# A hybrid layer with 64 streamed experts: the down weights move from SyncE's DMA queue to GpSimd's

## The chip, the cores and the metric

The kernel runs on one core of a Trainium2 chip. The metric is device time in microseconds (us) of one execution; less is better. A profiled execution also has a span, which reaches from the first to the last instruction of the program.

## What is computed

One layer on two groups of 128 tokens (prompt and sample), width 1024, in float32. A modulation from a conditioning vector, three token mixers, an output projection and a layer norm come first; then a mixture of 64 experts, of which each token takes eight, and one shared expert:

```python
scores = sigmoid(h @ w_router)
idx = top_k(scores + b_router, 8)
gate = 2.5 * scores[idx] / sum(scores[idx])          # zero for the other experts
hid = silu(h @ w_exp_gate[e]) * (h @ w_exp_up[e])    # 1024 -> 256, for every expert e
routed = sum over e of (hid * gate[e]) @ w_exp_down[e]   # 256 -> 1024
x = layer_norm(ALPHA * x + g2 * (routed + shared(h)))
```

An expert has a gate matrix and an up matrix of 1 MiB each and a down matrix of 1 MiB. All 64 are fetched from HBM once: 192 MiB.

## The kernel before

The engines' programs are written out by hand and meet at semaphores. The mixers come first (up to about 400 us), then the router ranks the experts by the number of tokens that chose them, and then the experts are worked off in an order set by that ranking.

A **load** is one expert's weights; there are 62 of them in a fixed order of 28 **sets** (`SET_LOADS`): two sets of one load each whose experts are known beforehand (experts 0 and 1, `FIXED`), then five times the pattern 2, 2, 4, 1, and then 2, 4, 2, 4, 1, 2. A set always fills the 128 columns of TensorE, with one, two or four experts side by side. The last two experts follow in a loop at the end (`late`).

Gate and up weights of a load lie together in one of 5 **up homes** in SBUF (2 MiB each), load n in the home of load n - 5; down weights lie in one of 6 **down homes** (1 MiB each), load n in the home of load n - 6. SyncE (SP) issues all these transfers in one program, and its DMA queue serves them in the order of issue. `ups(s)` fetches the gate and up weights of set s, each load after `up_done` says that the set which used the home before has been multiplied; `downs(s)` fetches the down weights, each after `y_done` says the same of its home (loads 1 to 5 wait only for the router's table or the mixers' end). SP's order is `ups(s)`, `downs(s - 1)`, `ups(s + 1)`, `downs(s)` and so on, so the down weights of a set are queued behind the gate and up weights of the next one. The experts' numbers come from the router's table, which `table_ready` announces; `ups(0)`, `ups(1)` and `downs(0)` are issued ahead of it.

TensorE's order (lines 1660 to 1810) is, turn by turn: `up(s)` (line 1694, gate and up products of a set), `gather` every second set (1678), `scatter` of an earlier set (1731), `down(s - 1)` (1720), `turn_hidden(s)`, `up(s + 1)`, and so on: the down products of a set come after the up products of the next one. GpSimd (POOL) has work in the mixers, splits the norm's output (line 701), stores and spreads the last modulation rows (`spread(3, gate2)`, line 704, by its own DMA queue), and is then without work. ScalarE and VectorE move the products out of PSUM.

Of the kernel before, what the change touches and what calls it, by code (L numbers as in the profile page):

```python
# [31 lines left out]
P = 128  # L32
D = 1024
KD = D // P
G = 2
TOK = G * P
# [27 lines left out]
FIXED = 2  # L64
# [33 lines left out]
def down_home(load):  # L98

    return load % DOWN_HOMES  # L100
# [10 lines left out]
def shape_constants():  # L111

    parts = []

    def put(name, a):
        at = sum(x.shape[1] for x in parts)
        CST_COLS[name] = (at, at + a.shape[1])
        full = np.zeros((P, a.shape[1]), np.float32)
        full[:a.shape[0]] = a
        parts.append(full)  # L120

    i = np.arange(P)
    put("ident", np.eye(P))
    put("ones", np.ones((P, P)))
    put("before", (i[:, None] < i[None, :]))
    put("row_sum", i[:, None] % COLS == np.arange(2)[None])
    put("slot_no", (np.arange(HALF) + 1.0)[None].repeat(P, 0))
    put("tok_no", i[:, None] + P * np.arange(G)[None] + 1.0)
    put("tok_row", (np.arange(TOK) + 1.0)[None].repeat(P, 0))
    put("late_no", np.arange(LATE_ITEMS)[None].repeat(P, 0))  # L130
    put("late_at", QUAD + HALF * np.arange(LATE_CHUNKS)[None].repeat(P, 0))
    put("room_at", np.array([a for a, _ in ROOM_STEPS])[None].repeat(P, 0))
    put("room_less", np.array([n for _, n in ROOM_STEPS])[None].repeat(P, 0))
    put("load_rank", np.array([r for ranks in SET_RANKS for r in ranks])[None].repeat(P, 0))
    put("job_rank", np.array(JOB_RANKS)[None].repeat(P, 0))
    put("job_at", np.array(JOB_ATS)[None].repeat(P, 0))
    put("tie", -(np.arange(N_EXP) / N_EXP + 2.0 * TOK * (np.arange(N_EXP) < FIXED))[None].repeat(P, 0))
    put("own_tie", -(i / N_EXP + 2.0 * TOK * (i < FIXED))[:, None])
    put("part_no", i[:, None])
    keep = sum(x.shape[1] for x in parts)  # L140
    scale = 1.0 / np.sqrt(P * FGD)
    angle = 2 * np.pi * ((i[:, None] * i[None, :]) % P) / P
    put("dft_t", np.concatenate([np.cos(angle), np.sin(angle)], 1) * scale)
    c = np.arange(FGD)
    angle = 2 * np.pi * ((c[:, None] * c[None, :]) % FGD) / FGD
    put("dft_c", np.concatenate([np.kron(np.eye(P // FGD), np.cos(angle)),
                                 np.kron(np.eye(P // FGD), -np.sin(angle))], 1))
    table = np.concatenate(parts, 1).astype(np.float32)

    masks = np.zeros((P, N_MASK, P), np.float32)  # L150
    for direction in range(2):
        for n, half in enumerate(LEVELS):
            same = (i[:, None] // (2 * half)) == (i[None, :] // (2 * half))
            s_late = (i[:, None] // half) % 2 == 1
            t_late = (i[None, :] // half) % 2 == 1
            pick = same & ~s_late & t_late if direction == 0 else same & s_late & ~t_late
            masks[:, direction * len(LEVELS) + n] = pick
    masks[:, -1] = np.eye(P)

    quarter = D // 4  # L160
    omega = (1.0 / (10000.0 ** (np.arange(quarter, dtype=np.float32) / np.float32(quarter)))).astype(np.float32)
    row, col = (i // 64).astype(np.float32), (i % 64).astype(np.float32)
    ar, ac = row[:, None] * omega, col[:, None] * omega
    pos = np.concatenate([np.sin(ar), np.cos(ar), np.sin(ac), np.cos(ac)], -1).astype(np.float32)
    return table, keep, masks.reshape(P, N_MASK * P), pos
# [112 lines left out]
def hybrid_layer(nc, x_prompt, x_sample, c, state_hgrn, c_ctx, w_ada, b_ada, w_in, b_gate, hgrn_lb, hgrn_norm,  # L278
# [5 lines left out]
    with ctx:  # L284
# [255 lines left out]
        def _(sp):  # L540
# [50 lines left out]
                for b, w in enumerate((w_exp_gate, w_exp_up)):  # L591
                    sp.dma_start(up_homes[:, at, b * PIECE:(b + 1) * PIECE], w[0, bass.ds(e, 1)].rearrange("a (p k) n -> p (a k n)", k=KD)).then_inc(up_in[at], 16)

            def load_down(load, e):
                at = down_home(load)
                sp.dma_start(down_home_at[at], w_exp_down[0, bass.ds(e, 1)].rearrange("a (p f) n -> p (a f n)", f=2)).then_inc(down_in[at], 16)

            def expert_of(load):
                if load < FIXED:
                    return load  # L600
# [10 lines left out]
                        sp.wait_ge(state_stored, 32)  # L611
                    load_up(load, expert_of(load))

            def downs(s):
                for load in range(FIRST_LOAD[s], FIRST_LOAD[s + 1]):
                    if load >= DOWN_HOMES:
                        sp.wait_ge(y_done, 2 * (set_of(load - DOWN_HOMES) + 1))
                    elif load == DOWN_HOMES - 1:
                        sp.wait_ge(split_free, 1)
                    elif load >= FIXED:  # L620
                        sp.wait_ge(h_lo_ready, G)
                    load_down(load, expert_of(load))

            for s in range(FIXED):
                ups(s)
            sp.wait_ge(mixer_done, 4)
            for s in range(FIXED - 1):
                downs(s)
            sp.wait_ge(table_ready, 1)
            for s in range(FIXED, N_SETS):  # L630
                ups(s)
                downs(s - 1)
            downs(N_SETS - 1)
            more = late_set_count(sp)
            with sp.Fori(0, more) as t:
                e = [sp.value_load(late_expert[0:1, bass.ds(t * 2 + i, 1)], min_val=0, max_val=N_EXP - 1) for i in range(2)]
                sp.wait_ge(late_free, val(Count(t, 1, 1)))
                for i in range(2):
                    load_up(N_LOADS + i, e[i])
                for i in range(2):  # L640
                    load_down(N_LOADS + i, e[i])

            for g, y in enumerate((y_prompt, y_sample)):
                sp.wait_ge(out_ready, g + 1)
# [4 lines left out]
        @block.gpsimd  # L649
        def _(pool):  # L650
            def store_row(n):

                if n + 1 < len(ADA_ROWS):
                    if n >= 1:
                        pool.wait_ge(*evacuated(("ada", ADA_ROWS[n - 1])))
                    load_bias(n + 1)
                pool.wait_ge(*evacuated(("ada", ADA_ROWS[n])))
                nc.gpsimd.dma_start(mod_dram[:, n * BANK:(n + 1) * BANK], mod_row[:, n % 2, :]).then_inc(mod_stored[n % 2], 16)

            def load_bias(n):  # L660
                c = ADA_ROWS[n]
                nc.gpsimd.dma_start(b_ada_sb[:, n % 2, :], b_ada[:, c * BANK:(c + 1) * BANK].rearrange("a n -> (a n)").partition_broadcast(G)).then_inc(b_ada_in[n % 2], 16)

            def spread(v, dst):

                for s in mod_stored:
                    pool.wait_ge(s, 16 * (v + 1))
                for g in range(G):
                    nc.gpsimd.dma_start(dst[:, g, :], row(mod_dram[g, v * D:(v + 1) * D])).then_inc(mod_in[v], 16)

            load_bias(0)
            late = 0
            for what, at in schedule(True):
                if what == "stage":
                    continue
                if what == "step":
                    d, g, n = STEPS[at]
                    if d is not None:
                        pool.wait_ge(exp_ready, at + 1)
                        if at >= 2:  # L680
                            pool.wait_ge(scratch_ready, SCRATCH_NO[("step", at - 2)] + 1)
                        nc.gpsimd.tensor_tensor(lev_k[:, at % 2], kgate[:, d, :, tok(g)], lev_e[:, at % 2],  # L682
                                                ALU.mult).then_inc(k_ready, 1)
                elif at[0] == "ada":
                    store_row(late)
                    if late == 2:
                        spread(0, mod_a)
                    if late == 4:
                        spread(1, mod_b)
                    late += 1  # L690
                elif at[1] >= 7 and at[2] == 0:
                    if at[1] > 7:
                        pool.wait_ge(*evacuated(("in", at[1] - 1, 1)))
                    c = at[1] - 7
                    nc.gpsimd.dma_start(b_gate_sb[:, :], row(b_gate[0, c * BANK:(c + 1) * BANK])).then_inc(b_gate_in, 16)
            pool.wait_ge(merged_ready, 2 * G)
            spread(2, scale2)
            nc.gpsimd.drain().then_inc(mixer_done, 1)
            for g in range(G):
                pool.wait_ge(split_ready, g + 1)  # L700
                nc.gpsimd.tensor_tensor(h_lo[:, g], h2_tok[:, g, :].rearrange("p (q k) -> p k q", k=KD), h_hi[:, g].bitcast(F32), ALU.subtract).then_inc(h_lo_ready, 1)
            for n in range(late, len(ADA_ROWS)):
                store_row(n)
            spread(3, gate2)
        @block.scalar
        def _(act):
            own = [0]
# [1123 lines left out]
```

## Time and profile before

| | us |
|---|---|
| device time, median of 3 runs | 949.46 (948.23 to 949.88) |
| device time of the profiled execution | 951.25 |
| its span | 949.1 |
| TensorE busy | 819.6 (86%) |
| VectorE busy | 317.5 (33%) |
| ScalarE busy | 154.8 (16%) |
| GpSimd busy | 69.8 (7%) |
| TensorE's wait for gate and up weights of experts | 40.1 |

The granted TensorE clock is 0.947 of full speed on average. The profile gives, for each of 40 equal slices of the span (23.7 us each), what the DMA engines moved in GB/s; it gives groups of equal instructions with the idle time ahead of them and what ended it; the chain of work that ended last; and DMA queues with their packets (q1 is SP's queue, q0 GpSimd's, q10 ScalarE's). HBM reads are 277.7 MB in all, of which the experts are 201 MB.

### The profile page before, as it was taken

To read this page: it belongs to the slowest core of one execution; us is meant where nothing else is said; L and a number is where in the kernel's file an instruction comes from. 1 tells how busy PE (TensorE), PEld (TensorE's weight loads), DVE (VectorE), ACT (ScalarE), POOL (GpSimd) and SP (SyncE) were. 2 spreads that over 40 slices of the span, in tenths; PEclk is the share of its full clock that TensorE was granted. 3 is DMA by queue.
4 is the path that set the end of the run, shared out by engine and by line. 5 is a ranking of instruction groups with operands and counts; after the bars stand their busy time and mean duration, and the time that the engine had idled before them with its cause. 6 is when DMAs were issued, how large, how long until landed. Compare 5 with 4: busy or idle time off the path is not lost.

```text
span 949.1 us, 10498 instructions
## 1 busy us (share of the span) xinstructions
PE 819.6 (86%) x3946; PEld 447.9 (47%) x3946; DVE 317.5 (33%) x656; ACT 154.8 (16%) x269; POOL 69.8 (7%) x64
## 2 busy tenths in 40 slices
PE   1699969988899999799999899899799897939882
PEld 0388448544455444675535445453454352505340
DVE  2120586666654427622222212212121121202116
ACT  1212342111112311211111101111111010101111
POOL 0000123344320000300000000000000000000000
PEclk9889979999999999899999989999899898969997
DMA  8962422556565277668699999999999999899901
GB/s 289 385 211 98 168 89 89 189 189 233 189 242 204 87 264 287 245 238 352 240 423 422 420 422 420 421 422 420 421 422 421 421 421 417 365 421 422 366 1 44
DMA packets 68001, 279.98 MB, mean 295 GB/s; under 512 B 8912, under 2 KB 10960, under 8 KB 43120
## 3 DMA queue, kind: packets, MB, share of 16 engines
q1 hardware_dynamic: 63888, 270.56, 71.6%
q0 software_dynamic: 2144, 5.84, 1.8%
q10 hardware_dynamic: 1920, 2.92, 0.9%
q8 instruction: 32, 0.52, 0.2%
q14 instruction: 17, 0.14, 0.0%
HBM read 277.69 MB, written 1.61 MB: 294 GB/s over the span
## 4 chain that ended last, share of the span: by engine, by line
PE 69%; DMA 13%; DVE 8%; issue 3%; ACT 2%; SPq 2%; POOL 2%; PEldq 0%; DVEq 0%; PEld 0%; ACTq 0%
PE bank L1694 23%; DMA up_homes<-in_w_exp_up 9%; PE bank L1720 9%; PE bank L1450 7%; PE bank L1678 5%; PE bank L1731 5%; PE bank L1457 4%; PE bank L1592 3%; PE bank L1576 3%; DMA up_homes<-in_w_ada 2%; DVE lev_e L1079 2%; PE bank L1430 2%; PE bank L1473 2%; PE bank L1602 1%; POOL lev_k L682 1%
## 5 line engine op out<-in xcount | busy, mean ns | idle before, releaser
L1694 PE MATMUL bank<-up_homes,x_g 128*64 128x512 f32 (+2 forms) x1024 | 217.5, 647 | 41.3 <-DMA up_homes<-in_w_exp_up 40.1
L1694 PEld LDWEIGHTS bank<-up_homes,x_g 128*64 128x64 f32 (+2 forms) x1024 | 72.1, 140 | 166.1 <-issue 164.4
L1457 PE MATMUL bank<-up_homes,down_homes 128*128 128x512 f32 x256 | 112.9, 594 | 2.0 <-issue 2.0
L1720 PE MATMUL bank<-down_homes,hid_t 128*32 128x512 f32 (+2 forms) x424 | 95.6, 599 | 0.7 <-ACT hid_t L912 0.7
L1324 DVE SCALAR_TENSOR_TENSOR hid<-silu_g,slot_gate,bank 128x256 f32<-128x256 f32 x29 | 13.9, 480 | 206.8 <-ACT silu_g L902 206.8
L1334 DVE TENSOR_TENSOR y_lo<-bank,y_hi 128x512 fp32r<-128x512 f32 x58 | 37.6, 687 | 119.7 <-ACT y_hi L897 119.7
L1457 PEld LDWEIGHTS bank<-up_homes,down_homes 128*128 128x128 f32 x256 | 47.4, 190 | 61.7 <-issue 61.7
L1450 PE MATMUL bank<-down_homes,up_homes 128*128 128x256 f32 x288 | 65.9, 390 | 2.3 <-DVE down_homes L1010 1.8
L1450 PEld LDWEIGHTS bank<-down_homes,up_homes 128*128 128x128 f32 x288 | 56.0, 196 | 11.3 <-issue 3.4
L682 POOL TENSOR_TENSOR lev_k<-up_homes,lev_e 128x512 f32<-128x512 f32 x28 | 47.6, 1700 | 179.7 <-ACT lev_e L828 175.7
L1678 PE MATMUL bank<-pick,h_hi 128*128 128x256 f32 x240 | 51.7, 297 | 0.0
L1731 PE MATMUL bank<-y_hi,put_back 128*128 128x512 f32 x116 | 47.9, 413 | 3.8 <-DVE y_lo L1334 3.8
L1720 PEld LDWEIGHTS bank<-down_homes,hid_t 128*32 128x32 f32 (+2 forms) x424 | 29.2, 130 | 44.5 <-issue 44.2
L1678 PE MATMUL bank<-pick,h_lo 128*128 128x256 f32 x240 | 49.0, 286 | 0.0
L902 ACT ACTIVATE silu_g<-bank 128x256 f32<-128x256 f32 x29 | 11.1, 384 | 231.2 <-PE bank L1694 231.2
L1473 PE MATMUL bank<-lev_q,lev_k 128*128 128x128 f32 x224 | 31.7, 291 | 19.7 <-POOL lev_k L682 18.1
L1731 PE MATMUL bank<-y_lo,put_back 128*128 128x512 f32 x116 | 46.0, 396 | 0.0
L1473 PEld LDWEIGHTS bank<-lev_q,lev_k 128*128 128x128 f32 x224 | 28.9, 201 | 28.5 <-issue 28.4
L1720 PE MATMUL bank<-down_extra,hid_t 128*32 128x512 f32 (+2 forms) x88 | 40.9, 608 | 0.0
L1678 PEld LDWEIGHTS bank<-pick,h_hi 128*128 128x128 f32 x240 | 37.8, 194 | 0.7
L1678 PEld LDWEIGHTS bank<-pick,h_lo 128*128 128x128 f32 x240 | 38.0, 194 | 0.0
L912 ACT ACTIVATE hid_t<-bank 128x256 f32<-128x256 f32 x29 | 11.1, 384 | 159.8 <-PE bank L1705 159.8
(241 smaller groups left out, 793.6 us busy)
## 6 DMA issues: line engine op xcount, KB each, us to landing
up_homes<-in_w_exp_gate SPq DMA_DIRECT2D x64, 1024.0 KB, 15.0
up_homes<-in_w_exp_up SPq DMA_DIRECT2D x64, 1024.0 KB, 17.2
down_homes<-in_w_exp_down SPq DMA_DIRECT2D x53, 1024.0 KB, 17.3
up_homes<-in_w_in SPq DMA_DIRECT2D x13, 2048.0 KB, 9.1
up_homes<-in_w_ada SPq DMA_DIRECT2D x12, 2048.0 KB, 9.4
down_extra<-in_w_exp_down SPq DMA_DIRECT2D x11, 1024.0 KB, 16.4
up_homes<-in_w_out SPq DMA_DIRECT2D x2, 2048.0 KB, 10.9
up_homes<-mod_dram POOLq DMA_DIRECT2D x4, 512.0 KB, 7.1
```

The costliest lines, as they stand in the source:

```text
L682: nc.gpsimd.tensor_tensor(lev_k[:, at % 2], kgate[:, d, :, tok(g)], lev_e[:, at % 2], ALU.mult).then_inc(k_ready, 1)
L1079: nc.vector.tensor_tensor(e[:, :, :, below, :], mid, b[:, :, :, below, :], ALU.subtract)
L1334: nc.vector.tensor_tensor(y_lo[:, h, :], y_bank[h][:, :], y_hi[:, h, :].bitcast(F32), ALU.subtract).then_inc(y_lo_ready, 1)
L1450: ins = mm(halves[:, a], w[:, k, ct * P:(ct + 1) * P], h_t[:, k, :], start=k == 0, stop=k == KD - 1)
L1457: ins = mm(out[:, :], h_t[:, k, tok(h)], w[:, k, :], start=k == 0, stop=k == KD - 1)
L1473: ins = mm(out[:, h * P:(h + 1) * P], lev_k[:, s % 2, h, :], query, start=True, stop=True)
L1576: ins = mm(out[:, :], left[:, k, tok(g)], right[:, k, cols], start=k == 0, stop=k == n_k - 1)
L1592: ins = mm(out[:, :], h_t[:, k, tok(g)], w[:, k, :], start=k == 0, stop=k == KD - 1)
L1678: ins = mm(y_bank[p % 2][:, u * SETS * QUAD:(u + 1) * SETS * QUAD], part[:, g, 2 * p + u, :], pick[:, g].rearrange("p i s -> p (i s)"), st ...
L1694: ins = mm(gu_bank[i * m:(i + 1) * m, :].rearrange("p (b n) -> p b n", b=2), x_g[:, k, st * QUAD + i * m:st * QUAD + (i + 1) * m], w[i][:, k],
L1720: ins = mm(y_bank[h][i * m:(i + 1) * m, :], hid_t[:, f, i * m:(i + 1) * m], w[i][:, f * D + h * BANK:f * D + (h + 1) * BANK], start=f == 0 ...
L1731: ins = mm(acc_bank[2 * g + h][:, :], put_back[:, st, g, :], y[:, h, :], start=False, stop=True, skip_group_check=True)
```

## The change

The transfers of the down weights are taken out of SP's program and put at the end of GpSimd's, behind `spread(3, gate2)`, with the same waits on the same semaphores; GpSimd now reads the experts' numbers for them from the table itself. SP's program holds the gate and up weights alone, in the same order. The loop for the two late experts is divided in the same way.

```diff
-    put("tie", -(np.arange(N_EXP) / N_EXP + 2.0 * TOK * (np.arange(N_EXP) < FIXED))[None].repeat(P, 0))
-    put("own_tie", -(i / N_EXP + 2.0 * TOK * (i < FIXED))[:, None])
+    fixed_last = 2.0 * TOK * np.maximum(FIXED - i, 0)
+    put("tie", -(i / N_EXP + fixed_last)[None, :N_EXP].repeat(P, 0))
+    put("own_tie", -(i / N_EXP + fixed_last)[:, None])
...
             for s in range(FIXED):
                 ups(s)
-            sp.wait_ge(mixer_done, 4)
-            for s in range(FIXED - 1):
-                downs(s)
             sp.wait_ge(table_ready, 1)
             for s in range(FIXED, N_SETS):
                 ups(s)
-                downs(s - 1)
-            downs(N_SETS - 1)
...
             spread(3, gate2)
+
+            def load_down(load, e):
+                at = down_home(load)
+                nc.gpsimd.dma_start(down_home_at[at], w_exp_down[0, bass.ds(e, 1)].rearrange("a (p f) n -> p (a f n)", f=2)).then_inc(down_in[at], 16)
...
+            def downs(s):
+                for load in range(FIRST_LOAD[s], FIRST_LOAD[s + 1]):
+                    if load >= DOWN_HOMES:
+                        pool.wait_ge(y_done, 2 * (set_of(load - DOWN_HOMES) + 1))
+                    elif load == DOWN_HOMES - 1:
+                        pool.wait_ge(split_free, 1)
+                    elif load >= FIXED:
+                        pool.wait_ge(h_lo_ready, G)
+                    load_down(load, expert_of(load))
+
+            downs(0)
+            pool.wait_ge(table_ready, 1)
+            for s in range(1, N_SETS):
+                downs(s)
...
```

The change of the constants `tie` and `own_tie` gives experts 0 and 1 a fixed order between themselves at the end of the ranking, where the kernel before left it to their counts.

## Rows read from the trace of the kernel before

**Rows 1.** The page: GB/s in 40 slices, and the costliest group.
```profile
GB/s 289 385 211 98 168 89 89 189 189 233 189 242 204 87 264 287 245 238 352 240 423 422 420 422 420 421 422 420 421 422 421 421 421 417 365 421 422 366 1 44
...
L1694 PE MATMUL bank<-up_homes,x_g 128*64 128x512 f32 (+2 forms) x1024 | 217.5, 647 | 41.3 <-DMA up_homes<-in_w_exp_up 40.1
```

**Rows 2.** Windows: stretch, length, busy us of PE to POOL, clock, DMA share, GB/s.
```profile
419.00:425.00 6.00, 5.73 (x14) 2.27 (x12) 0.00 (x0) 0.00 (x0) 0.00 (x0) 1.00 0.14 59
...
449.00:457.00 8.00, 8.00 (x38) 3.02 (x38) 1.77 (x3) 1.75 (x4) 0.00 (x0) 1.00 0.05 20
...
474.00:545.00 71.00, 66.83 (x361) 32.81 (x360) 17.22 (x45) 10.74 (x23) 0.00 (x0) 0.99 1.01 422
545.00:612.00 67.00, 64.05 (x336) 31.16 (x336) 14.32 (x36) 9.37 (x20) 0.00 (x0) 0.96 1.01 421
...
800.00:848.00 48.00, 32.39 (x204) 14.83 (x204) 7.16 (x18) 4.69 (x10) 0.00 (x0) 0.86 0.95 391
848.00:949.00 101.00, 74.80 (x364) 37.37 (x364) 27.95 (x55) 12.05 (x25) 0.00 (x0) 0.87 0.54 222
```

**Rows 3.** TensorE's waits from 474 to 900 us: total, times, longest.
```profile
PE bank L1694 <- DMA up_homes<-in_w_exp_up: 40.1, 6, 15.7
```

**Rows 4.** Chain that ended last, pieces in order of time: start, length, what.
```profile
449.01 7.02 PE bank L1694 x32
...
545.24 9.85 PE bank L1694 x64
...
612.33 8.74 PE bank L1694 x64
...
680.78 8.64 PE bank L1694 x64
...
748.04 9.15 PE bank L1694 x64
...
800.62 8.46 PE bank L1694 x64
...
848.67 10.03 PE bank L1694 x64
```

**Rows 5.** Timeline of SP's DMA issues: start, length, line, tiles, count.
```profile
375.28 0.47 SPq L596 DMA_DIRECT2D down_homes<-in_w_exp_down  x1
...
404.77 0.36 SPq L592 DMA_DIRECT2D up_homes<-in_w_exp_gate  x1
...
434.51 1.43 SPq L596 DMA_DIRECT2D down_homes<-in_w_exp_down  x2
...
471.07 1.44 SPq L596 DMA_DIRECT2D down_homes<-in_w_exp_down  x2
...
555.86 0.33 SPq L592 DMA_DIRECT2D up_homes<-in_w_exp_gate  x1
```

**Rows 6.** Timeline of GpSimd: its last DMA issues.
```profile
399.41 1.10 POOL L669 DMA_DIRECT2D gate<-mod_dram  x2 [1.60 <-DMA mod_dram<-mod_row]
```

**Rows 7.** DMA issues from 404 to 410 us: count, size, us to landing.
```profile
up_homes<-in_w_exp_gate SPq DMA_DIRECT2D x1, 1024.0 KB, 4.8
up_homes<-in_w_exp_up SPq DMA_DIRECT2D x1, 1024.0 KB, 7.0
```

**Rows 8.** DMA queues from 344 to 350 us: packets, MB, share of 16 engines.
```profile
DMA packets 722, 2.29 MB, mean 381 GB/s; under 512 B 44, under 2 KB 44, under 8 KB 721
...
q0 software_dynamic: 246, 0.94, 42.5%
q10 hardware_dynamic: 218, 0.83, 35.3%
q1 hardware_dynamic: 257, 0.50, 22.9%
```

**Rows 9.** All DMA packets from 474 to 800 us.
```profile
DMA packets 18826, 137.27 MB, mean 421 GB/s; under 512 B 2084, under 2 KB 2084, under 8 KB 2084
```

**Rows 10.** GpSimd's queue from 206 to 216 us (one 256 KB transfer, 2 KB rows).
```profile
q0 software_dynamic: 80, 0.26, 9.0%
```

More of the change, by code:

```diff
@@ L592, in load_up @@
                     sp.dma_start(up_homes[:, at, b * PIECE:(b + 1) * PIECE], w[0, bass.ds(e, 1)].rearrange("a (p k) n -> p (a k n)", k=KD)).then_inc(up_in[at], 16)
-            def load_down(load, e):
-                at = down_home(load)
-                sp.dma_start(down_home_at[at], w_exp_down[0, bass.ds(e, 1)].rearrange("a (p f) n -> p (a f n)", f=2)).then_inc(down_in[at], 16)
             def expert_of(load):
@@ L612, in ups @@
                     load_up(load, expert_of(load))
[L614 to L622, printed above, removed]
             for s in range(FIXED):
                 ups(s)
-            sp.wait_ge(mixer_done, 4)
-            for s in range(FIXED - 1):
-                downs(s)
             sp.wait_ge(table_ready, 1)
@@ L639, in _ @@
                     load_up(N_LOADS + i, e[i])
-                for i in range(2):
-                    load_down(N_LOADS + i, e[i])
             for g, y in enumerate((y_prompt, y_sample)):
@@ L704, in _, with expert_of @@
             spread(3, gate2)
+            def load_down(load, e):
+                at = down_home(load)
+                nc.gpsimd.dma_start(down_home_at[at], w_exp_down[0, bass.ds(e, 1)].rearrange("a (p f) n -> p (a f n)", f=2)).then_inc(down_in[at], 16)
+            def expert_of(load):
+                if load < FIXED:
+                    return load
+                return pool.value_load(load_expert[0:1, load:load + 1], min_val=0, max_val=N_EXP - 1)
+            def downs(s):
[11 more added lines that the diff above has]
+                downs(s)
+            more = late_set_count(pool)
+            with pool.Fori(0, more) as t:
+                e = [pool.value_load(late_expert[0:1, bass.ds(t * 2 + i, 1)], min_val=0, max_val=N_EXP - 1) for i in range(2)]
+                pool.wait_ge(late_free, val(Count(t, 1, 1)))
+                for i in range(2):
+                    load_down(N_LOADS + i, e[i])
         @block.scalar
```

## The prediction

> **What bounds the kernel now.** I read the page first [rows 1]: from slice 21 to slice 37 the DMA engines move 421 GB/s almost without a break, and TensorE's costliest group, the up products, idles 40.1 us for expert weights. The waits say that these are six waits [rows 3], and the chain that ended last says where: each of the six ends at an `up` of a set of four loads (sets 8, 12, 16, 20, 23, 25), which starts at 545.2, 612.3, 680.8, 748.0, 800.6 and 848.7 [rows 4]. The windows tell the rest [rows 2]. From 474 to 800 the engines are full; the three steps between the first four stalls are 67.1, 68.5 and 67.3 us, and one period of the pattern (nine loads, 27 MiB = 28.3 MB) takes 28.3 / 0.4213 = 67.2 us. So **bandwidth sets the pace to 848.7**; TensorE has 64.0 us of work in a period at most. After 848.7 nothing waits for weights any more, and 100.4 us to the end are TensorE's own chain. Before 474 the pace is TensorE's and the homes', and the DMA engines stand idle in between (59 GB/s in 419 to 425, 20 in 449 to 457).
>
> The question is therefore one: when do the weights of set 25 land? That is the bytes to be moved by then, at 2.49 us per MiB, plus the time in which the DMA engines have nothing to do.
>
> **What is free.** The order of the constants touches two experts' ranks and no instruction: nothing. GpSimd does nothing from 404 on (0.00 us busy in each window), so its program can carry the 64 issues with their waits and table reads; two of its issues took 1.10 us [rows 6], and one is needed each 7.5 us. SP loses as many issues, but it was the wait for homes and not issuing that held it. Behind GpSimd's new waits nothing is queued. `downs(0)` goes from 375.3 [rows 5] to behind the spread of `gate2`, about 400.5 [rows 6]; a lone megabyte landed 4.8 us after its issue [rows 7], so it is there by 407, and `down(0)`, which in TensorE's order stands right before `up(2)`, ends only at 449.0, where that begins [rows 4]. No cost while that cover of 38 us stands; without it, at most its 2.5 us of transfer.
>
> **The start.** Between 404.8 and 545.2 the kernel before lands the up weights of loads 2 to 18 (34 MiB) and the down weights of loads 1 to 12: 46 MiB, 114.5 us of transfer, so about 26 us idle. SP's single order is the reason: the downs of loads 2 and 3 are issued at 434.5, those of 4 and 5 at 471.1, because they stand behind `ups` that wait for a home [rows 5]. On GpSimd's queue loads 1 to 5 go as soon as the table is there, 6 and 7 after the first two `down`s. By 474 that is four more downs (loads 4 to 7), and 4 x 2.49 = 10 us of the idle time are filled.
>
> But they fill it with weights that nobody needs yet, and it goes on so: a down is fetched as soon as its home is free. When TensorE waits for `up(8)`, `down(6)` is done, so the downs to load 18 may go, against 12 in the kernel before, where 13 to 18 stood behind the ups of set 8. With equal shares (next paragraph) about 17.5 of them have landed by then. That is 5.5 MiB x 2.49 = 13.7 us more, less the 10 us filled: `up(8)` starts **3.7 us later** (1.2 to 5 for 16.5 to 18 landed).
>
> **The share of the two queues.** Between 344 and 350 us three queues had work waiting, and the engines took 246 packets from GpSimd's, 218 from ScalarE's and 257 from SP's, although SP's were 2 KB and the others 4 KB [rows 8]: one packet from each in turn, whatever its size. SP's expert packets are 8 KB (137.27 MB in 18826 packets, of which 2084 are the small ones of semaphores [rows 9]). GpSimd's queue shows no 8 KB row. Its 2 KB rows went as 64 packets of 4 KB and 16 semaphores [rows 10]: joined, never cut. So its 8 KB rows move in packets of 8 KB (half of the bandwidth for each queue) or of 4 KB (a third for the downs). No row shows cutting, so I take a half and keep a third as a rival.
>
> **The stall itself.** In the kernel before, while a four-load `up` runs and holds four of five up homes, the DMA engines stay busy with six downs queued behind. After the change those have landed already. From the landing of the last up weights: `up` runs 9.1 us (mean of the six [rows 4]; an unwaited one takes 7.1); SP's next issue follows 0.8 us behind its end (555.86 against 555.09 [rows 4, 5]); from its first issue to landing a load's pair takes 7.4 us (0.4 for the first issue [rows 5] and 7.0 from the second [rows 7]) for 5.0 us of data, so 2.4 us of start and finish. In these 12.3 us there is one up load in a free home (5.0 us) and what is left of the last two downs, whose homes came free when the wait began: between nothing and 2.5 us. So **the engines idle for 4.8 to 7.3 us** after each four-load stall. The downs had the whole wait to land, and at half a share two of them need 10 us, about the length of the longer wait; I take 6.
>
> **The sum.** Five such holes lie between `up(8)` and `up(25)` (behind sets 8, 12, 16, 20, 23): 30 us. The kernel before has 3.5 us idle in that stretch (391 of 421 GB/s over 48 us [rows 2]), which is the hole's own place behind set 23, so 26.5 net. The bytes between the two stalls are equal. With 3.7 from the start: `up(25)` starts 30 us later, and with it the end, since the 100 us behind it need three more loads' up weights only. TensorE cannot make it good: its work in a period is shorter than the transfer already. The profiled execution (951.25, of which 949.1 span) becomes 981.5; it lies 1.8 above the median, so the median of 949.46 becomes **979.7**. With holes of 4.8 to 7.3 and the start's bounds: 21.7 to 38, or 971 to 988. The clock adds nothing new: in the kernel before it is these six `up`s that run slower behind a wait, and they are priced so.
>
> **Rivals.**
> - *A third for the downs.* In packets of 4 KB two or three downs are still queued when the last up weights land, and they fill 7.3 us of hole to about 0.7. The start: some 15.5 downs landed, 3.5 x 2.49 - 10 = -1.3. Sum: -1.3 + 5 x 0.7 - 3.5 = -1.3, from -5 to +4: 948 (945 to 954). The Trainium skill ("DMA: Bandwidth & Descriptors", section "SWDGE vs HWDGE vs iDMA") prefers packets of at most 4096 B on GpSimd's path, which would be this case; the joined 2 KB rows agree, and no run shows 8 KB rows there.
> - *Faster: SP's queue goes first.* If the downs get only what the ups leave, the 10 us gained before 474 stay gained, and the 3.5 us idle goes too: -4 to -13, 941 as its middle. It decides when the downs' share in a stall falls clearly under a third, so that the queued downs outlast the hole and each megabyte not taken brings the ups 2.5 us forward. The even turn of three queues [rows 8] speaks against it.
> - *Nothing happens.* With the engines at 421 GB/s either way the order of the bytes would not count: 949.5. The Trainium skill says so (the same page, "Issuing engines are not separate DMA queues": transfers of all engines share the same 16 DMA engines, and a second issuer saves issue time alone). By that rule the sum is zero; what the rows add is that the homes limit how much can be queued.
> - *Slower still.* With three queues mixed the engines moved 381 GB/s, 10% under the 421 of one [rows 8, 2], though in small packets. If half of that loss stays with 8 KB packets, 444 us of transfer grow by 22: 1002.
>
> **How the numbers follow.** Forecast 0.60; slower still 0.12; a third 0.15 (of it 0.05 faster, 0.06 the same, 0.04 slower); SP first 0.08; nothing 0.05. Within 0.2% (1.9 us, about what a measurement here can tell from no change): 0.11; faster 0.13; slower 0.76. The range leaves out SP first, most of the third's lower part and what lies above half the mixing loss: 949 to 1003.
>
> **What would show it.** Right: 6 us without transfer beginning some 6 us after each four-load `up` starts; stalls 73 us apart in place of 67; 390 GB/s in place of 421 from 545 to 800; TensorE's wait for up weights near 70 us in place of 40; 67 MB on q0 in packets of 8 KB. Wrong: packets of 4 KB there, no hole behind `up(8)`, or SP's ups landing at full rate while downs are queued.

## The result and the profile after

| | before | after |
|---|---|---|
| device time, median (lowest to highest) | 949.42 (948.23 to 949.88) | 982.43 (978.85 to 985.74) |
| ratio, 95% interval | | 1.0349 (1.031 to 1.0388) |
| profiled execution / its span | 951.25 / 949.1 | 981.55 / 979.5 |
| TensorE's wait for up weights | 40.1 | 70.3 |
| POOL busy | 69.8 | 103.5 |

The change costs 33 us, 3.5%. The bytes are the same, and no engine has more work than before but GpSimd, whose 64 issues (103.5 - 69.8 = 33.7 us, 0.53 each) lie off the path. The page after, with the same two rows as [rows 1] and the two queues:

```profile
GB/s 297 372 190 169 89 86 97 229 207 239 207 246 152 62 336 301 253 391 237 370 421 421 315 417 421 333 424 423 304 424 422 327 424 422 288 422 325 315 18 43
...
q1 hardware_dynamic: 54672, 203.45, 53.1%
q0 software_dynamic: 11360, 72.95, 18.4%
...
L1705 PE MATMUL bank<-up_homes,x_g 128*64 128x512 f32 (+2 forms) x1024 | 217.3, 647 | 71.5 <-DMA up_homes<-in_w_exp_up 70.3
```

The 421 GB/s of before, broken only in one slice (365 [rows 1]), now have a notch in each third slice: 315, 333, 304, 327, 288. The up products (line 1705, 1694 before) take as long as before and wait 30 us longer. The windows show the notches; columns as in [rows 2]:

```profile
404.80:474.00 69.20, 67.25 (x309) 40.31 (x308) 15.91 (x51) 8.50 (x18) 3.02 (x6) 0.97 0.85 342
474.00:551.87 77.87, 67.39 (x366) 33.39 (x365) 17.45 (x45) 10.73 (x23) 5.80 (x11) 0.96 0.99 407
...
480.00:495.00 15.00, 15.00 (x97) 5.76 (x96) 2.95 (x6) 3.11 (x7) 1.58 (x3) 1.00 0.90 348
...
545.00:557.00 12.00, 5.13 (x28) 1.46 (x32) 0.00 (x0) 0.00 (x0) 0.00 (x0) 0.57 0.99 412
557.00:563.00 6.00, 6.00 (x48) 2.51 (x40) 0.48 (x1) 0.38 (x1) 0.00 (x0) 1.00 0.11 20
563.00:630.00 67.00, 57.14 (x301) 28.63 (x304) 13.85 (x35) 8.99 (x19) 4.75 (x9) 0.92 1.01 419
630.00:636.00 6.00, 6.00 (x46) 2.51 (x40) 0.83 (x2) 0.38 (x1) 0.00 (x0) 1.00 0.28 67
702.00:709.00 7.00, 7.00 (x55) 2.86 (x48) 0.48 (x1) 0.38 (x1) 0.00 (x0) 0.93 0.16 64
776.00:782.00 6.00, 6.00 (x48) 2.49 (x40) 0.48 (x1) 0.38 (x1) 0.00 (x0) 1.00 0.20 72
835.00:842.00 7.00, 7.00 (x59) 3.13 (x52) 0.48 (x1) 0.38 (x1) 0.00 (x0) 0.92 0.04 13
```

Read one period: in the stall ahead of `up(8)` (545 to 557) TensorE is idle for more than half of the time and the DMA engines are full. Then it turns round: from 557 to 563 TensorE is busy throughout (6.00 of 6.00) and the DMA engines move 20 GB/s. From 563 they are full again. The chain gives the starts of the six `up`s of four-load sets, as in [rows 4]:

```profile
551.87 9.21 PE bank L1705 x64
...
625.15 8.41 PE bank L1705 x64
...
697.68 9.69 PE bank L1705 x64
...
771.57 8.59 PE bank L1705 x64
...
830.35 9.91 PE bank L1705 x64
...
880.37 8.80 PE bank L1705 x64
```

The steps between the first four are 73.3, 72.5 and 73.9 us, where before they were 67.1, 68.5 and 67.3.

### The profile page after: what moved, and what is told of

The parts are those of the page before. It is cut to its first block, busy times and chain, and to the rows that moved or that the text cites. A ratio compares the mean times of both kernels' runs of the same rounds, so it can differ in the third digit from the quotient of the medians.

```text
span 979.5 us, 10518 instructions
## 1 busy us (share of the span) xinstructions
PE 820.7 (84%) x3946; PEld 450.4 (46%) x3946; DVE 317.5 (32%) x656; ACT 154.8 (16%) x269; POOL 103.5 (11%) x129
## 3 DMA queue, kind: packets, MB, share of 16 engines
q0 software_dynamic: 11360, 72.95, 18.4%
## 4 chain that ended last, share of the span: by engine, by line
PE 67%; DMA 15%; DVE 8%; issue 3%; ACT 2%; SPq 2%; POOL 1%; PEldq 0%; DVEq 0%; ACTq 0%; PEld 0%
PE bank L1705 22%; DMA up_homes<-in_w_exp_up 12%; PE bank L1731 8%; PE bank L1461 7%; PE bank L1689 5%; PE bank L1742 5%; PE bank L1468 4%; PE bank L1603 3%; PE bank L1587 3%; DMA up_homes<-in_w_ada 2%; PE bank L1441 2%; DVE lev_e L1090 2%; PE bank L1484 2%; PE bank L1613 1%; POOL lev_k L662 1%
## 5 line engine op out<-in xcount | busy, mean ns | idle before, releaser
L1705 PE MATMUL bank<-up_homes,x_g 128*64 128x512 f32 (+2 forms) x1024 | 217.3, 647 | 71.5 <-DMA up_homes<-in_w_exp_up 70.3
L688 POOL DMA_DIRECT2D down_homes<-in_w_exp_down x53 | 28.0, 528 | 378.7 <-issue 378.6
L1731 PE MATMUL bank<-down_extra,hid_t 128*32 128x512 f32 (+2 forms) x88 | 39.8, 595 | 0.0
```

The source lines that it names most:

```text
L688: nc.gpsimd.dma_start(down_home_at[at], w_exp_down[0, bass.ds(e, 1)].rearrange("a (p f) n -> p (a f n)", f=2)).then_inc(down_in[at], 16)
L1705: ins = mm(gu_bank[i * m:(i + 1) * m, :].rearrange("p (b n) -> p b n", b=2), x_g[:, k, st * QUAD + i * m:st * QUAD + (i + 1) * m], w[i][:, k],
L1731: ins = mm(y_bank[h][i * m:(i + 1) * m, :], hid_t[:, f, i * m:(i + 1) * m], w[i][:, f * D + h * BANK:f * D + (h + 1) * BANK], start=f == 0 ...
```

## The experiments

The theory: the DMA engines take packets from the two queues in turn, so weights that nobody needs yet take bandwidth from the up weights that TensorE waits for; and they have landed when the homes of a four-load set are held by its running `up`, so that nothing is left to fetch. The time in which the DMA engines then move almost nothing is called a hole below. Rivals: GpSimd's queue itself is at fault (q0, which the profile calls software_dynamic), or the mixing of two queues; or the early order is at fault alone, on whatever queue; or the share of each queue counts, not its being fetched early; or the size of the packets does not set the share. Ratios are to the kernel before on the same chip.

| kernel | median | before | ratio (95%) |
|---|---|---|---|
| `third` | 962.38 | 951.14 | 1.0117 (1.0101 to 1.0134) |
| `two_thirds` | 1009.84 | 951.14 | 1.0631 (1.0599 to 1.0663) |
| `hold` | 950.72 | 951.14 | 0.9990 (0.9967 to 1.0014) |
| `act` | 991.90 | 951.14 | 1.0440 (1.0411 to 1.0469) |
| `tie` | 949.76 | 949.42 | 1.0010 (0.9990 to 1.0030) |
| `order_start` | 945.35 | 949.42 | 0.9954 (0.9935 to 0.9972) |
| `order_both` | 943.63 | 949.42 | 0.9936 (0.9913 to 0.9959) |
| `order_list` | 940.31 | 949.42 | 0.9910 (0.9883 to 0.9936) |
| `down_rows` | 955.64 | 950.99 | 1.0052 (1.0036 to 1.0069) |
| `up_rows` | 959.97 | 950.99 | 1.0097 (1.0070 to 1.0123) |

### The share of the queues: `third` and `two_thirds`

`third` is the kernel after with each down in two transfers of 512 KB, so that its packets hold 4 KB:

```diff
-                nc.gpsimd.dma_start(down_home_at[at], w_exp_down[0, bass.ds(e, 1)].rearrange(...)).then_inc(down_in[at], 16)
+                for f in range(2):
+                    nc.gpsimd.dma_start(down_home_at[at][:, f * D:(f + 1) * D], w_exp_down[0, bass.ds(e, 1)].rearrange(...)[:, f * D:(f + 1) * D]).then_inc(down_in[at], 16)
...
-                    pe.wait_ge(down_in[down_home(load)], val(16 * count(DOWN_HOMES)))
+                    pe.wait_ge(down_in[down_home(load)], val(32 * count(DOWN_HOMES)))
```

> The changed kernel, but each down transfer is issued as two of 512 KB whose rows are 4 KB instead of 8 KB; the bytes, the homes and the waits stay. Theory of the equal turn (one packet from each queue in turn; downs that are fetched early take bandwidth from the up weights for which TensorE waits, and leave the DMA engines without work while a four-load up runs): the downs get a third instead of a half, two or three of them are still queued when the last up weights land and fill the hole, so about 950 us (944 to 957), with less than 2 us without transfer behind each stall. Rival, that GpSimd's software queue itself is what costs: twice as many issues and packets, so no gain, 982 or more. Rival, that the packets' size does not set the share: 982.

`two_thirds` does the same to SyncE's gate and up transfers and leaves the downs as they are in the kernel after.

> The changed kernel, but SP issues the gate and up weights in transfers of 512 KB with rows of 4 KB; the downs keep rows of 8 KB. Theory of the equal turn: the downs get two thirds while both queues have work, so all six have landed before the up weights of a four-load set and the hole behind each stall is the full 7 us; the first stall comes 5 us later than in the kernel before instead of 4: 994 us (986 to 1002). Rival, that GpSimd's software queue itself costs: its transfers are as before, 982. Rival, that the packets' size does not set the share: 982.

The queues in a stretch in which both have work waiting (packets, MB, share of the 16 engines' time), first of the kernel after from 515 to 531 us:

```profile
DMA packets 910, 6.69 MB, mean 418 GB/s; under 512 B 95, under 2 KB 95, under 8 KB 95
...
q0 software_dynamic: 451, 3.31, 50.2%
q1 hardware_dynamic: 456, 3.34, 50.0%
```

`third`, 536 to 551 us:

```profile
q1 hardware_dynamic: 575, 4.19, 67.1%
q0 software_dynamic: 576, 2.10, 35.0%
```

`two_thirds`, 514 to 521 us:

```profile
q0 software_dynamic: 259, 1.93, 66.5%
q1 hardware_dynamic: 266, 0.97, 34.8%
```

The count of packets is equal each time, and the bytes follow from the packets' size: a half, a third and two thirds for the downs. This also says that GpSimd's queue moves the 8 KB rows of the change uncut. The Trainium skill ("DMA: Bandwidth & Descriptors", section "Queues, rings and completion order") says that each DMA engine goes round its queues and drains a whole packet of one before it turns to the next. These rows agree as far as the counts go, 451 against 456; how many of the profile's packets one turn holds they do not show.

The more the downs get, the slower: 962, 982 and 1010 us (ratios 1.012, 1.035 and 1.063). The hole behind `up(8)` follows them. Windows of `third`:

```profile
560.00:563.00 3.00, 3.00 (x16) 1.77 (x14) 0.83 (x2) 0.38 (x1) 0.00 (x0) 1.00 0.55 132
563.00:631.00 68.00, 60.88 (x326) 29.40 (x322) 13.52 (x34) 8.99 (x19) 9.51 (x18) 0.92 1.01 412
```

The same of `two_thirds`:

```profile
559.00:566.00 7.00, 7.00 (x55) 2.77 (x48) 0.48 (x1) 0.38 (x1) 0.00 (x0) 0.93 0.01 2
```

So the direction and the mechanism hold, but both kernels came out 12 to 16 us above what was expected of them, outside both ranges. `third` shows a second cost: its full stretch moves 412 GB/s, where the kernel after has 419 from 563 to 630.

### What 4 KB packets cost: `down_rows` and `up_rows`

The kernel before, one queue and its order, with the downs (or the gate and up weights) in 4 KB rows by the same edit.

> The kernel before (one queue) with its downs in two transfers of 512 KB and rows of 4 KB, as in the run with a third. It prices the small packets alone. In that run a packet of 4 KB took 166 ns against 315 to 319 for one of 8 KB, so 5% more for the same bytes; 52 MiB of downs ahead of the last stall x 2.49 us x 5% = 7 us. Theory that the 11 us left in the run with a third are the packets' price and not the share's: 956 us (954 to 959). Rival, that the hole's filling was not complete there: 949 to 951.

> The kernel before (one queue) with its gate and up weights in transfers of 512 KB and rows of 4 KB, as in the run with two thirds. 114 MiB x 2.49 us x 5% = 14 us: 963 us (959 to 968); with it that run's 1010 falls into 14 for the packets and 46 for the share. Rival, that the share alone made the 60 us: 949 to 952.

They cost 4.7 and 9.0 us, less than the 7 and 14 that were expected. The window from 545 to 612 of `down_rows`, where the kernel before has 421 GB/s [rows 2]:

```profile
545.00:612.00 67.00, 64.05 (x336) 31.14 (x336) 14.33 (x36) 9.37 (x20) 0.00 (x0) 0.96 1.02 417
```

The same window of `up_rows`:

```profile
545.00:612.00 67.00, 63.27 (x336) 31.01 (x336) 13.88 (x36) 9.38 (x20) 0.00 (x0) 0.96 1.02 413
```

With a third of the bytes in 4 KB packets the engines move 1% less, with two thirds 2%. So 4.7 of the 11.2 us that `third` loses, and 9.0 of the 58.7 of `two_thirds`, can be the packets' own price; the theory puts the rest down to the share and the holes. Small packets and two queues together seem to cost somewhat more than the packets alone: the full stretch of `third` moves 412 GB/s, that of `down_rows` 417, with the same bytes in 4 KB packets. No run prices this by itself.

### The queue or the order: `hold` and `act`

`hold` is the kernel after, and GpSimd issues the downs of a set only when that set's up weights have landed. Queue, issuer and packets stay those of the change:

```diff
+                    last = FIRST_LOAD[s + 1] - 1
+                    pool.wait_ge(up_in[up_home(last)], 32 * (last // UP_HOMES + 1))
                     load_down(load, expert_of(load))
```

> The changed kernel with one more wait: GpSimd issues the downs of a set only when the up weights of that set have landed. All downs still go by GpSimd's queue. Theory of the equal turn: the up weights for which TensorE waits no longer share with downs of later sets, and the downs of the set itself are left to fill the time in which its up runs, so no hole: 947 us (942 to 953), a little under the kernel before because the first downs still go early. Rival, that GpSimd's software queue itself costs (slower transfers, late issues): it stays near 982, or above, since each issue comes later.

`act` takes GpSimd out: ScalarE issues the downs on its own hardware queue, as early as the change does (loads 1 to 4 with the router's table, each later one right behind the `y_high` that ends the use of its home).

```diff
+            def downs_after(s):
+                fetch_downs([load + DOWN_HOMES for load in range(FIRST_LOAD[s], FIRST_LOAD[s + 1]) if load + DOWN_HOMES < N_LOADS])
...
                 y_high(2 * j - 2)
+                downs_after(2 * j - 2)
                 silu(2 * j)
```

> The downs go by ScalarE's hardware queue instead of GpSimd's, issued as soon as their homes are free (behind the evacuation of the down products, where ScalarE next waits for an up of 7 us). Theory of the equal turn: what counts is that there are two queues and that the downs go early, so the same loss as in the changed kernel: 982 us (974 to 992), with 6 us without transfer behind each four-load stall. Rival, that GpSimd's software queue itself costs: 949 or little more.

Windows of `hold`:

```profile
480.00:495.00 15.00, 15.00 (x93) 5.75 (x86) 3.69 (x8) 2.56 (x6) 1.59 (x3) 1.00 1.01 418
...
545.00:613.00 68.00, 62.96 (x336) 31.11 (x336) 14.32 (x36) 9.38 (x20) 4.77 (x9) 0.95 1.01 418
...
800.00:846.00 46.00, 32.38 (x204) 15.28 (x204) 7.17 (x18) 4.69 (x10) 3.18 (x6) 0.87 1.01 420
```

Its wait for up weights, and the start of `up(25)` in its chain:

```profile
PE bank L1707 <- DMA up_homes<-in_w_exp_up: 39.8, 7, 11.8
...
846.85 9.78 PE bank L1707 x64
```

With one wait the whole 33 us are gone: the notches are filled, TensorE waits 39.8 us for up weights, and the time is that of the kernel before within what is measured. So GpSimd as issuer and its queue cost nothing that the medians can tell. In the profile the two queues move 417 to 418 GB/s from 545 to 800, where one moves 421, and `up(23)` comes 1.3 us later than before (801.92 against 800.62).

The expectation had a small gain for `hold`, because the first downs still go early. It did not come from there: `up(8)` starts at 545.13, in the kernel before at 545.24. The profile does show 1.8 us at `up(25)` (846.85 against 848.67), and they come from the last stretch, which moves 420 GB/s from 800 where before has 391 [rows 2]. The interval of the ratio includes 1, so the gain isn't resolved.

`act` loses at least as much as the change, and its window has the same hole:

```profile
562.00:568.00 6.00, 6.00 (x48) 2.50 (x40) 0.48 (x1) 0.38 (x1) 0.00 (x0) 1.00 0.11 23
```

ScalarE's queue does no better: what costs is that a second queue fetches the downs early, whichever engine issues them. `act` is 9 us slower than the change (7 in the profiled executions). Of those, 5.4 are there when `up(8)` starts (557.31 against 551.87), 3.7 already at `up(4)` (483.87 against 480.17), although SP's first transfer behind the table goes 3.4 us sooner (400.55 against 403.91). TensorE's waits in `act` name ScalarE, which issues DMAs and copies activations in turn, for a part of it, and the rest stays open:

```profile
PE bank L1685 <- ACT x_g L905: 3.5, 1, 3.5
```

### The order alone, on one queue: `order_start`, `order_both`, `order_list`

If only the order of the transfers counts, SyncE's single queue can have the gain without the loss. `order_start` is the kernel before with the downs of loads 1 to 5 moved ahead of the up weights of load 4, into the idle time of the start. `order_both` also moves downs 49 to 52 ahead of the up weights of load 54, against the hole behind set 23; its list of moves is `[(1, 6, 4), (49, 53, 54)]`. `order_list` places each down by hand (the last lines of this cut):

```diff
+            for first, end, ahead_of in [(1, 6, 4)]:
+                moved = [("down", load) for load in range(first, end)]
+                order = [x for x in order if x not in moved]
+                at = order.index(("up", ahead_of))
+                order[at:at] = moved
...
+            downs_behind = [4, 4, 4, 4, 4, 9, 9, 11, 11, 13, 16, 16, 17, 19, 20, 20, 20, 21, 21, 21, 24, 24, 28, 29, 29, 29, 30, 30, 31, 32, 38, 38, 38, 38, 38, 39, 40, 41, 41, 41, 47, 47, 47, 47, 47, 48, 49, 53, 53, 53, 53, 58, 59, 60, 60, 60, 60, 60, 62, 62, 62]
+            for load in range(FIXED, N_LOADS + 1):
+                order += [("down", n + 1) for n, at in enumerate(downs_behind) if at == load]
+                order += [("up", load)] if load < N_LOADS else []
```

> The kernel before (one queue, SP's) with one thing of the change done in its order: the downs of loads 1 to 5 are issued ahead of the up weights of load 4, so that they fill the DMA engines' idle time at the start; from there on the order is as before. Theory of the equal turn: what hurts in the change is not that the downs go early but that they go on taking half of the bandwidth in each stall; so the early ones alone make it faster: the wait of 4.4 us ahead of set 8 goes, 4 to 5 us: 945 us. Rival, that early downs cost in themselves, since they come ahead of up weights that are needed sooner: 950 to 955.

> As the kernel with the early start in one queue, and besides the downs of set 23 (loads 49 to 52) are issued ahead of the up weights of load 54, for whose home SP waits while the DMA engines have nothing to do (3.5 us idle between 800 and 848 us in the kernel before). Theory: only idle time of the DMA engines counts, and each microsecond of it that is filled with what is needed by then anyway comes off the end: 4.5 and 3.5 to 4 us, about 942 us (939 to 945). Rival, that early downs cost in themselves: 950 or more.

> One queue (SP's), with the downs of all sets placed by hand where SP would otherwise wait for a home, and held back where the up weights of a four-load set are due. Theory that idle time of the DMA engines is what the order can still save: 938 us (935 to 944), with less than 18 us of idle time left, all of it ahead of 475 us. Rival, that the one queue's first order has no such reserve: 949.

The chain of `order_start` shows `up(8)` 6.7 us earlier than before and, at 7.00 us, with no wait ahead of it. 2.4 of the 6.7 are there already at `up(2)`, which no wait for weights precedes (446.65 against 449.01 [rows 4]), so they are hardly the edit's. The rest, some 4.4, is the wait that the kernel before has there, as expected:

```profile
446.65 7.02 PE bank L1700 x32
...
538.50 7.00 PE bank L1700 x64
...
841.76 8.83 PE bank L1700 x64
```

Its window of the last stretch still has the hole behind set 23:

```profile
800.00:842.00 42.00, 26.78 (x171) 13.21 (x164) 7.16 (x18) 4.69 (x10) 0.00 (x0) 0.88 0.93 384
```

In `order_both` that window is nearly full. The 1.7 us between the two medians are less than their intervals can tell apart; in the profiled executions, counted from `up(2)`, `up(25)` comes 3.6 us sooner than in `order_start` (391.5 us against 395.1, and 399.7 before):

```profile
800.00:843.00 43.00, 34.57 (x203) 15.48 (x199) 7.16 (x18) 4.69 (x10) 0.00 (x0) 0.86 1.01 417
```

`order_list` is the fastest: 940.31, 0.9% under the kernel before and 42 us under the change. Its windows are full from 474 to 840:

```profile
474.00:800.00 326.00, 302.32 (x1627) 148.75 (x1629) 70.05 (x178) 45.29 (x97) 0.00 (x0) 0.97 1.01 420
800.00:840.00 40.00, 32.29 (x188) 14.61 (x180) 5.12 (x13) 3.33 (x7) 0.00 (x0) 0.85 1.01 418
```

Its waits (total, times, longest) are 22.7 us for up weights, and now 8.7 for downs:

```profile
PE bank L1695 <- DMA up_homes<-in_w_exp_up: 22.7, 6, 9.4
PE bank L1721 <- DMA down_homes<-in_w_exp_down: 8.7, 2, 7.7
```

It doesn't reach `up(25)` sooner than `order_both`, though: from `up(2)` it takes 391.4 us against 391.5. What it has more in the profiled executions comes behind that point. Its last long wait, the 7.7 us, stands ahead of `down(23)`, and `up(25)` follows without one and takes 7.00 us, where it takes 9.75 in `order_both` and 10.03 before [rows 4]:

```profile
840.20 7.00 PE bank L1695 x64
```

So downs that go early are no loss by themselves: the few that fit into idle time are a gain. No run fetches all of them early by one queue, so what that order would cost without a second queue's equal turn is not shown.

### The constants: `tie`

The kernel before with the change of `tie` and `own_tie` alone.

> The kernel before with only the constants of the change (the fixed order of experts 0 and 1); the downs stay in SP's queue. Every theory: no instruction changes, so 949 to 951 us, no difference. It is here to leave the 33 us to the queues alone.

1.0010 (0.9990 to 1.0030): no difference that can be measured, as priced.

## Why the prediction was right, step by step

The forecast was +30.2 us to 979.7; measured are +33.0 to 982.43, and in the profiled executions +30.3 (span +30.4). Its mechanism is the one that the traces show: the signs that it named are there, with steps of 73 us between the stalls, 70.3 us of waits, 67.1 MB more on q0 in packets of 8 KB (72.95 - 5.84), and 383 GB/s from 545 to 800 where it had 390. By its own terms, in the spans:

| term | predicted | measured |
|---|---|---|
| `up(8)` later | +3.7 | +6.6 |
| `up(8)` to `up(25)` | +26.5 | +25.1 |
| from `up(25)` to the end | 0 | -1.3 |

That the sum fits the profiled executions to 0.2 us is in part luck: the first term is 2.9 too small, and outside its own bounds of 1.2 to 5; the other two are 1.4 and 1.3 too large.

**The stretch between the stalls** was right, with small errors in two of its terms. All DMA packets from `up(8)` to `up(25)` of the kernel before (545.24 to 848.67):

```profile
DMA packets 17332, 126.31 MB, mean 416 GB/s; under 512 B 1926, under 2 KB 1926, under 8 KB 1926
```

And of the kernel after (551.87 to 880.37):

```profile
DMA packets 17183, 125.27 MB, mean 381 GB/s; under 512 B 1904, under 2 KB 1904, under 8 KB 1904
```

At 421 GB/s before needs 300.0 of its 303.4 us, so 3.4 idle (taken as 3.5). After needs 297.6 of 328.5: 30.9 idle (taken as 30). The bytes between the two stalls are not equal, as the prediction had it, but 1.04 MB, 2.4 us, fewer. So 27.5 - 2.4 = 25.1. In the windows the five holes lose 5.7, 5.0, 5.9, 5.0 and 6.8 us (such as 6 x (1 - 20/421) = 5.7), 28.4 in all, each inside the bounds of 4.8 and 7.3. The other 2.5 lie outside these windows, between which the engines move 415 to 421 GB/s.

**The start** is the term that was mis-sized. Its working was: more bytes, less the idle time that they fill. All DMA packets from 404.8 to `up(8)` (545.24) of the kernel before:

```profile
DMA packets 6739, 49.18 MB, mean 350 GB/s; under 512 B 740, under 2 KB 740, under 8 KB 742
```

And of the kernel after (to 551.87):

```profile
DMA packets 7588, 55.39 MB, mean 377 GB/s; under 512 B 832, under 2 KB 832, under 8 KB 832
```

The difference, 6.21 MB, is 14.8 us (predicted 13.7). For the idle time, windows of the kernel before:

```profile
404.80:474.00 69.20, 67.22 (x314) 40.06 (x314) 16.58 (x53) 8.51 (x18) 0.00 (x0) 0.98 0.69 277
...
480.00:495.00 15.00, 15.00 (x96) 5.80 (x89) 3.49 (x7) 2.77 (x7) 0.00 (x0) 1.00 1.02 424
```

By 474 the change moves 342 GB/s in place of 277: over 69.2 us that fills 10.7 us (predicted 10) of the 23.7 us idle there before (predicted about 26). But from 474 to `up(8)` it moves 407 GB/s over 77.87 us, where the kernel before has 422 [rows 2]: 2.6 us idle that weren't there. They lie behind `up(4)` (480.17 to 487.17), with 348 GB/s from 480 to 495 against 424 before. Set 4 is a set of four loads too, though TensorE doesn't wait ahead of it. The prediction put the holes behind stalls; a hole needs only the homes held by a running four-load `up` and the downs already landed. This sixth hole is what it missed: 14.8 - 10.7 + 2.6 = 6.7, against 6.6 measured. `hold`, where that window moves 418 GB/s, agrees.

**The share** of a half was right, and by the row it was taken from: an equal turn whatever the size of the packet [rows 8].

**At nothing** were priced the constants (`tie`), GpSimd's issues and `downs(0)`; nothing in the traces speaks against that, and `up(4)`, ahead of every wait for expert weights, starts at 480.17 against 479.62. The clock: the six waited `up`s take 9.10 us on average after and 9.15 before, so it adds nothing, though the mean granted clock falls from 0.947 to 0.927 with the longer waits (0.57 in 545 to 557).

**The rivals.** *Slower still* fell: with two queues mixed evenly the engines move 418 GB/s (515 to 531), within 1% of the 421 of one [rows 2]. *Nothing happens* fell by 33 us. The Trainium skill (the same page, "Issuing engines are not separate DMA queues") says that transfers share the same 16 engines whoever issues them; the 418 GB/s agree with it. That section doesn't say that the order of the bytes would not count, and the 33 us come from that order. *SP's queue first* fell by 451 against 456 packets. *A third* fell for the change itself, whose 8 KB rows went uncut (3.31 MB in 451 packets), and its price of 948 was wrong too: the kernel that is this case ran 962.4. All packets of `third` from `up(8)` to `up(25)` (551.42 to 862.83, 311.4 us):

```profile
DMA packets 22801, 125.08 MB, mean 402 GB/s; under 512 B 2527, under 2 KB 2527, under 8 KB 12564
```

At the 413 GB/s of its full stretches (412 and 414) these bytes take 302.9 us, so 8.5 are idle; the rival had 5 x 0.7 = 3.5. At 421 they would take 297.1, so the packets cost 5.8, which the rival had at nothing. And its start, -1.3 there, measured +6.2 (551.42 against 545.24), of which 2.6 are there at `up(2)` already (451.61 against 449.01 [rows 4]). The queued downs that should have filled each hole filled only a part of it: 3 us at 132 GB/s are left behind `up(8)`.

The medians lie 33.0 us apart and the profiled executions 30.3: the one of before is 1.8 above its median, the one of after 0.9 below. The terms above account for the profiled ones. Of the 1.3 us by which the end is shorter, 1.2 are `up(25)` itself, 8.80 us against 10.03 [rows 4].

## What to carry to other kernels

Where bandwidth is the bound and buffers limit how much can be queued, a queue of their own did not make transfers cheaper here: it gave them an equal packet turn against the urgent ones (451 against 456), and it took away the backlog that filled the moments in which nothing else may be issued. So look for what is queued when the big buffers are all held, and keep the late-needed transfers for that moment, by one queue with an order placed by hand (`order_list`) or by a wait on the urgent ones' arrival (`hold`). Fill early idle time with the few transfers that fit there and no more: five downs moved forward gained 4 us, all of them fetched by a second queue as early as their homes allowed lost 33.

## What was not expected of the hardware

- Two queues that mix 8 KB packets evenly move almost as much as one (418 against 421 GB/s), where three queues of 2 and 4 KB packets had 381 [rows 8].
- Packets of 4 KB cost 1% of the rate with a third of the bytes in them (417) and 2% with two thirds (413).
- GpSimd's queue takes 8 KB rows as packets of 8 KB: 3.31 MB in 451 packets, of which about one in nine is under 512 B, as in the whole (1904 of 17183).
